# Two-block transformer kernel: the context's load, turn and norm in the second layer's feed-forward stage, a token norm by tiles, parameter rows issued in the first layer's, and another order of the beginning

### What is the reference?

```python
def first_block(x, mem, ...):
    for l in range(DEPTH):                     # DEPTH = 2
        y = hybrid_mixer(x, cos, sin, mix_w_in[l], mix_b_in[l], ...)
        x = layer_norm(ALPHA * x + y, ln1_g[l], ln1_b[l])
        y = memory_cross_attention(x, mem, xa_w_q[l], xa_w_kv[l], xa_w_o[l])
        x = layer_norm(ALPHA * x + y, ln2_g[l], ln2_b[l])
        y = swiglu_ffn(x, ffn_w_in[l], ffn_w_down[l])
        x = layer_norm(ALPHA * x + y, ln3_g[l], ln3_b[l])
    return x

def second_block(x, c, ctx, c_ctx, ...):       # one layer
    csh1, csc1, ... = adaln_params(c_ctx, w_mod, b_mod)
    sh1, sc1, g1, sh2, sc2, g2 = adaln_params(c, w_mod, b_mod)
    hz = modulate(rmsnorm(ctx, norm1), csh1, csc1)
    ctx_st = context_states(hz, w_in, conv_w, ...)      # hz @ part of w_in, delta rule
    h = modulate(rmsnorm(x, norm1), sh1, sc1)
    y, _ = token_mixer(h, w_in, conv_w, ..., ctx_st)    # h @ w_in, conv, delta rule, pooling
    x = x + g1 * y
    h = modulate(rmsnorm(x, norm2), sh2, sc2)
    x = x + g2 * expert_choice_ffn(h, w_router, w_gate, w_up, w_down)
    return rmsnorm(x, norm_f)
```

### Which lines change?

At the beginning the tokens come in two halves and are turned by halves; the memory is loaded behind C_A and C_G and turned inside the first projection. The second block's small rows are issued from the scalar engine's queue. In the first layer the first projection takes C_A's products before C_G's and waits for the parameter rows only afterwards. In the first layer's feed-forward stage the queue issues the second layer's rows, and one ring slot is given back at the last output tile. In the second layer's feed-forward stage the queue loads the context, waiting for the first four hidden products; TensorE turns it and sums its squares between the first half's output tiles; ScalarE and VectorE norm it there. The tokens' RMS sums are taken by token, tile by tile, as the last layer norm's tiles come out, and the next projection waits for one normed tile at a time.

```diff
--- before.py
+++ after.py
...

             sp.dma_start(consts[:, :], A["consts"][:, 0:N_FIRST]).then_inc(const_in, 16)
             sp.dma_start(rope_a.bitcast(I32), A["positions"].broadcast_to([P, S])).then_inc(const_in, 16)
-            sp.dma_start(xload, A["x"][0].rearrange("(t p) d -> p t d", p=P)).then_inc(x_in, 16)
-            sp.dma_start(memload, A["mem"][0].rearrange("(t p) d -> p t d", p=P)).then_inc(x_in, 16)
-            sp.wait_ge(ready, 2)
...
+            for i in range(2):
+                half = slice(i * ST // 2, (i + 1) * ST // 2)
+                sp.dma_start(xload[:, half], A["x"][0].rearrange("(t p) d -> p t d", p=P)[:, half]).then_inc(x_in[i], 16)
...
+            def rows(l):
...
+                sp.wait_ge(rows_used, l + 1)
+                row(PB_CQ, "mix_b_in", 0, 4)
...
+                sp.dma_start(tap_rows[0:TAPS * CT, :],
+                             A["conv_dw_w"][bass.ds(l, 1)].rearrange("a k (t p) -> (a k t) p", p=P)).then_inc(rows_in, 16)
...
                 matrix(C_A, "mix_w_in", CONV0, CW)
-
...
                 matrix(C_G, "mix_w_in", CONV0 + CW, CW)
+                if l == 0:
+                    sp.dma_start(memload, A["mem"][0].rearrange("(t p) d -> p t d", p=P)).then_inc(mem_in, 16)
+
+                if l == 0:
+                    rows(0)
                 matrix(C_QKV, "mix_w_in", 0, CONV0)
...
                     half_no, t, hidden_tile = ffn_chunk(n)
+                    if n == N_FFN + 4 and l + 1 < DEPTH:
+                        rows(l + 1)
+                    if n == N_FFN + 4 and l + 1 == DEPTH:
+                        sp.wait_ge(ffn_mm.sem, ffn_mm.at(l, 4))
+                        sp.dma_start(ctx_in, A["ctx_2"][0].rearrange("(t p) d -> p t d", p=P)).then_inc(ctx_loaded, 16)
...
-            sp.dma_start(ctx_in, A["ctx_2"][0].rearrange("(t p) d -> p t d", p=P)).then_inc(small_in, 16)
...
-            pe.wait_ge(x_in, 32)
-            for f in range(2 * KT):
-                if f >= 4:
-                    pe.wait_ge(turned_out, f - 3)
-                src, n = (xload, ST) if f < KT else (memload, MT)
-                for t in range(n):
-                    mm = pe.transpose(ps[f % 4][:, t * P:(t + 1) * P],
-                                      src[:, t, (f % KT) * P:(f % KT + 1) * P], ident)
+            def turn_x(i):
+
+
+                pe.wait_ge(x_in[i], 16)
+                for g in range(4):
+                    for f in (2 * g, 2 * g + 1):
+                        for t in range(2):
+                            mm = pe.transpose(ps[4 * i + g][:, ((f % 2) * 2 + t) * P:((f % 2) * 2 + t + 1) * P],
...
+                    mm.then_inc(turned, 1)
+
+            def turn_mem(g, bank):
...
+                for f in (2 * g, 2 * g + 1):
+                    for t in range(MT):
+                        mm = pe.transpose(bank[:, ((f % 2) * 2 + t) * P:((f % 2) * 2 + t + 1) * P],
+                                          memload[:, t, f * P:(f + 1) * P], ident)
                 mm.then_inc(turned, 1)
-            pe.wait_ge(turned_out, 2 * KT)
+
+            turn_x(0)
+            turn_x(1)
+            pe.wait_ge(turned_out, 2)

             pe.wait_ge(small_in, 10 * 16)
-            pe.transpose(ps[6][:, 0:P], par_rows[:, :], ident).then_inc(p2_mm, 1)
-            pe.transpose(ps[7][:, 0:P], tap_rows[:, :], ident).then_inc(p2_mm, 1)
+            pe.transpose(ps[0][:, 0:P], par_rows[:, :], ident).then_inc(p2_mm, 1)
+            pe.transpose(ps[1][:, 0:P], tap_rows[:, :], ident).then_inc(p2_mm, 1)
             pe.wait_ge(p2_ev, 2)
             pe.sem_inc(rows_used, 1)
-            pe.wait_ge(cond_ok, 2)
+            pe.wait_ge(turned_out, 8)

...
+                def by_tokens(bank, src, start, stop=None):

                     for j in range(ST):
                         mm = pe.matmul(ps[bank][j * 32:(j + 1) * 32, 0:P], ones[:, 0:32], src[:, j * P:(j + 1) * P],
-                                       start=start, stop=not start)
+                                       start=start, stop=not start if stop is None else stop)
                         say_spent(mm)
                     return mm
...
+                            if k == 0 and wp == rp:
+                                say_spent(mm)
...
+                def turn_parameters():
+                    pe.wait_ge(rows_in, l * (17 * 16) + 17 * 16)
+                    pe.transpose(ps[6][:, 0:P], par_rows[:, :], ident).then_inc(par_mm.sem, 1)
+                    pe.transpose(ps[7][:, 0:P], tap_rows[:, :], ident).then_inc(par_mm.sem, 1)
+
+                if l >= 1:
+                    turn_parameters()
                 arrived(C_A)
-                arrived(C_G)
-                for k in range(KT):
-                    if l >= 1:
+                order = [(j, k) for j in range(2) for k in range(KT)] if l == 0 else [(j, k) for k in range(KT) for j in range(2)]
+                for i, (j, k) in enumerate(order):
+                    if l >= 1 and j == 0:
                         pe.wait_ge(x_ok.sem, x_ok.at(l - 1, 2 * KT + k + 1))
-                    for j in range(2):
-                        mm = pe.matmul(ps[j][:, :], w(C_A + j, 0, KT, CW)[:, k, 0:P], xT[:, k, :], start=(k == 0), stop=(k == KT - 1))
-                        if k == KT - 1:
-                            mm.then_inc(proj_mm.sem, 1)
+                    if j == 1 and k == 0:
+                        arrived(C_G)
+                    mm = pe.matmul(ps[j][:, :], w(C_A + j, 0, KT, CW)[:, k, 0:P], xT[:, k, :], start=(k == 0), stop=(k == KT - 1))
+                    if k == KT - 1:
+                        mm.then_inc(proj_mm.sem, 1)
+                if l == 0:
+                    turn_parameters()
                 pe.wait_ge(par_ev.sem, par_ev.at(l, 2))
                 pe.sem_inc(rows_used, 1)
                 for t in range(1, CT):
...
                         mm.then_inc(proj_mm.sem, 1)
+                    if l == 0 and t == 1:
+                        pe.wait_ge(mem_in, 16)
+                        turn_mem(0, ps[6])
+                        turn_mem(1, ps[7])
+                    if l == 0 and t == 2:
+                        pe.wait_ge(glu.sem, glu.at(l, 1))
+                        turn_mem(2, ps[0])
+                        turn_mem(3, ps[1])
+                        pe.wait_ge(turned_out, 10)
...
+                if l == 0:
+                    pe.wait_ge(turned_out, 12)
                 for n in (0, 1, 4, 2, 3):
...
+                def turn_context(t):
+
+
+                    if 1 <= t <= 4:
+                        g = t - 1
+                        if g == 0:
+                            pe.wait_ge(ctx_loaded, 16)
+                            pe.wait_ge(ffn_ok.sem, ffn_ok.at(l, HALF))
+                        for f in (2 * g, 2 * g + 1):
+                            for i in range(CTX // P):
+                                mm = pe.transpose(ps[2 + g][:, ((f % 2) * 2 + i) * P:((f % 2) * 2 + i + 1) * P],
+                                                  ctx_in[:, i, f * P:(f + 1) * P], ident)
+                        mm.then_inc(ctx_mm, 1)
+                    if t == 6:
+                        pe.wait_ge(ctx_ev, 1)
+                        pe.wait_ge(ctx_acc, 3)
+                        for i in range(2):
+                            mm = pe.matmul(ps[2][:, 0:CTX], ones, squares[:, 0, i * CTX:(i + 1) * CTX], start=(i == 0), stop=(i == 1))
+                        mm.then_inc(n_mm, 1)
+
                 for n in range(N_FFN, SPLIT_CHUNKS):
...
                             pe.wait_ge(ffn_ok.sem, ffn_ok.at(l, t - 3))
+                        if l + 1 == DEPTH and t == HALF + 2:
+                            pe.wait_ge(ctx_ev, 4)
+                            pe.wait_ge(n_std, 1)
...

+                        if n == SPLIT_CHUNKS - 1:
+                            give_back(1)
                         mm = split_product(ps[out_bank[t % 4]], lambda i, k: w_cols(n, i, k * P),
                                            lambda i, k: h_split[i][:, k, :], HALF, hidden_ready)
                         mm.then_inc(res_mm.sem, 2 if n == SPLIT_CHUNKS - 1 else 1)
                         if half_no == 1 and t == 1:
                             shift(2)
-
-                give_back(LAYER_CHUNKS - C_SPLIT + 2)
+                        if half_no == 0 and l + 1 == DEPTH:
+                            turn_context(t)
+
+                give_back(LAYER_CHUNKS - C_SPLIT + 1)
                 norm_sums(2)
-
-
-            pe.wait_ge(x_ok.sem, LAYERS_DONE)
+                if l + 1 == DEPTH:
+
+                    for t in range(KT):
+                        pe.wait_ge(n_sq, 4 + t + 1)
+                        by_tokens(0, squares[:, t % 2, :], t == 0, t == KT - 1).then_inc(n_mm, 1)
+                    pe.wait_ge(n_rec, 1)
+                    spread(1, std[:, 3 * P:4 * P]).then_inc(n_mm, 1)
+
...


-            pe.wait_ge(small_in, 16 * SMALL)
-            for f in range(KT):
-                if f >= 4:
-                    pe.wait_ge(ctx_ev, f - 3)
```

(235 more changed lines are left out.)

64 lines of the change are left out of this document (24 added, 40 removed).

### What did one profiled run look like?

One profiled execution on the slowest core, in us unless ns is written; L12 is line 12 of the kernel. 1 busy time (PEld: TensorE's weight loads), 2 busy tenths in 40 slices (PEclk: granted clock), 3 DMA queues, 4 the chain that ended last, 5 costly groups with the idle time before them and its releaser, 6 DMA issues.

```text
span 2846.6 us, 33443 instructions
## 1 busy us (share of the span) xinstructions
PE 2592.4 (91%) x14370; PEld 1684.8 (59%) x14370; DVE 1247.9 (44%) x1921; ACT 719.9 (25%) x1156; POOL 152.7 (5%) x102
## 2 busy tenths in 40 slices
PE   5998999999998989999999994997888688999997
PEld 3445676888884446767888872563787533444332
DVE  2964446533345963546433343426545522221112
ACT  2153242322221243333222224114221122100101
POOL 0000000000000000000000000700232100000000
PEclk8999999999999999999999997988999898999999
DMA  4234312224322234212334322101000216999997
GB/s 147 79 111 144 107 60 60 74 81 117 87 72 92 85 119 148 89 60 60 89 86 114 87 75 107 60 30 59 3 3 2 90 59 272 421 421 421 421 421 316
DMA packets 243370, 380.54 MB, mean 134 GB/s; under 512 B 21754, under 2 KB 182807, under 8 KB 218519
## 3 DMA queue, kind: packets, MB, share of 16 engines
q1 hardware_dynamic: 243222, 378.41, 37.0%
HBM read 376.28 MB, written 2.10 MB: 133 GB/s over the span
## 4 chain that ended last, share of the span: by engine, by line
PE 80%; DVE 8%; DMA 6%; ACT 3%; issue 1%; SPq 1%; DVEq 0%; ACTq 0%; PEldq 0%
PE banks L996 31%; PE banks L931 9%; PE banks L1675 9%; PE banks L1320 8%; PE banks L1445 4%; PE banks L979 2%; DMA ring<-in_w_up 2%; PE banks L1243 1%; PE banks L1028 1%; PE banks L983 1%; DMA ring<-in_w_gate 1%; PE banks L1621 1%; PE banks L1219 1%; DVE arena L2774 1%; DMA arena<-in_w_up 1%
## 5 line engine op out<-in xcount | busy, mean ns | idle before, releaser
L1920 ACT ACTIVATE w_hi<-ring 128x2048 fp32r<-128x2048 f32 (+1 forms) x100 | 174.6, 1746 | 433.5 <-PE banks L996 433.5
L2387 DVE TENSOR_TENSOR w_lo<-ring,w_hi 128x2048 fp32r<-128x2048 f32 (+1 forms) x96 | 198.6, 2069 | 150.0 <-ACT w_hi L1920 148.7
L996 PE MATMUL banks<-ffn_x_hi,w_hi 128*128 128x512 f32 x640 | 249.0, 389 | 0.0
L996 PE MATMUL banks<-ffn_x_lo,w_hi 128*128 128x512 f32 x640 | 249.0, 389 | 0.0
L996 PE MATMUL banks<-ffn_x_hi,w_lo 128*128 128x512 f32 x640 | 249.0, 389 | 0.0
L2511 DVE SCALAR_TENSOR_TENSOR arena<-arena,taps 128x512 f32<-128x512 f32 x240 | 166.1, 747 | 2.5
L2688 DVE TENSOR_TENSOR squares<-gates,banks 128x512 f32<-128x512 f32 x44 | 30.3, 688 | 281.6 <-PE banks L996 270.8
L1320 PE MATMUL banks<-zT,ring 128*128 128x512 f32 x320 | 144.8, 610 | 7.7 <-issue 6.9
L931 PE MATMUL banks<-xT,ring 128*128 128x512 f32 x320 | 138.7, 593 | 0.0
L996 PE MATMUL banks<-ffn_hidden_hi,w_hi 128*128 128x512 f32 x352 | 137.7, 391 | 0.0
L996 PE MATMUL banks<-ffn_hidden_hi,w_lo 128*128 128x512 f32 x352 | 137.0, 389 | 0.0
(11 more groups left out here) (431 smaller groups left out, 4366.1 us busy)
## 6 DMA issues: line engine op xcount, KB each, us to landing
ring<-in_ffn_w_in SPq DMA_DIRECT2D x88, 512.0 KB, 4.7
ring<-in_w_down SPq DMA_DIRECT2D x30, 1024.0 KB, 23.1
arena<-in_w_gate SPq DMA_DIRECT2D x29, 1024.0 KB, 23.0
arena<-in_w_up SPq DMA_DIRECT2D x29, 1024.0 KB, 22.2
ring<-in_w_gate SPq DMA_DIRECT2D x26, 1024.0 KB, 21.9
ring<-in_w_up SPq DMA_DIRECT2D x26, 1024.0 KB, 22.6
arena<-in_w_down SPq DMA_DIRECT2D x26, 1024.0 KB, 24.9
ring<-in_w_mod SPq DMA_DIRECT2D x24, 1024.0 KB, 7.3
```

What stands on the lines that cost most here:

```text
L996: mm = pe.matmul(bank[:, :], weights(wp, k), rhs(rp, k), start=(k == 0 and wp == rp), stop=(k == n - 1 and wp == 1))
L1920: nc.scalar.activation(hi[:, 0:m], raw[n % 2][:, 0:m], ACT.Copy).then_inc(f_hi.sem, 1)
L2387: ins = V.tensor_tensor(lo[:, 0:m], raw[n % 2][:, 0:m], hi[:, 0:m].bitcast(F32), ALU.subtract)
```

### How long did it take before?

| what | value |
|---|---|
| median of 3 runs | 2849.73 us (2848.05 to 2850.25) |
| profiled execution, its span | 2849.29 us, 2846.6 us |
| busy share: PE, PEld, DVE, ACT, POOL | 91%, 59%, 44%, 25%, 5% |
| chain that ended last, by engine | PE 80%, DVE 8%, DMA 6%, ACT 3%, issue 1%, SPq 1% |
| PE busy, 0 to 40 us | 11.24 us, DMA 238 GB/s |
| PE busy, 860 to 880 us | 7.17 us, granted clock 0.72, DMA 290 GB/s |
| PE busy, 1700 to 1760 us, in thirds | 5.63, 9.85 and 7.39 us, granted clock 0.71, 0.69, 0.74 |
| DMA rate of the best 3.25 us slices in 0 to 30 us | 399 to 414 GB/s |

### Faster or slower?

Faster: a run takes 2.3% less time than it did.

The changed kernel took 2783.41 us (median of 4 runs, 2781.38 to 2784.3) against 2848.89 us for the one before: ratio 0.9769, 95% interval 0.9752 to 0.9786, or 65.5 us less. The profiled span fell from 2846.6 to 2779.6 us, while TensorE's busy time only went from 2592.4 to 2578.7 us.

The account below looks back on a forecast made before the run. TensorE, carrying 80% of the chain, was taken to bound the kernel, with three gaps to shorten: 16 + 9 + 40 - 5 = 60 us less, so 2790 us, 8 times in 10 between 2778 and 2806.

Parts of the forecast that it names:

- What the gaps lose shortens the end: Whole kernel: TensorE works at its pace around three gaps, so time taken out of them should shorten the end.
- strongest rival: Later stages: experts' weight stream takes gains back, entry worth 20 us or less; or convolution does, beginning 10 or less.
- Entry to the second block, minus 40: Second block: projection starts near 1725 us instead of 1765.31, 7 to 8 us after the last layer-norm tile.
- Work added to the feed-forward, plus 5: Second layer's feed-forward: 16 transposes at 3.66 us and two sums, 4.5 us, with small waits 5 us more.
- Beginning, minus 16: First projection: product starts near 18 us, 20 earlier; the memory's 16 transposes take back 3.7 us inside it.
- Step to the second layer, minus 9: Second layer's start: gap was 17.2 us; first normed tile out some 6 us after the sums, C_G some 8.
- Slower if the feed-forward's raw buffers run late: Feed-forward: held-back context load delays two raw buffers, some 2 us at each of 35 chunks, 2865 us; slower 0.02.
- Sum: Whole kernel: the three gaps' savings less the added feed-forward work give 60 us less, so 2790 us.

### Why was the prediction right, and which of its terms were off?

The main cause of the measured 65.5 us is that TensorE stands still less long at three places (the beginning, the step from the first to the second layer, and the entry to the second block), and that the time taken out of them reaches the end nearly in full. With the entry to the second block put back alone the kernel took 37.0 us more, with the beginning put back alone 18.9, with the step between the layers put back alone 8.8: together 64.7 us of the 65.5, where each difference carries some 4 us of noise.

- **What the gaps lose shortens the end.** Right. The strongest rival is that a later stage sets the end and takes a good part back. If the experts' weight stream (421 GB/s) did so, the first of these runs would have shown 20 us or less; if VectorE's convolution did, the second would have shown 10 us or less.
- **Entry to the second block, minus 40.** Right: the stretch from the last feed-forward product to the next projection went from 63.3 to 22.9 us, 40.4 less. Behind the last layer-norm tile it takes 7.0 us (1688.91 to 1695.93), where 7 to 8 were forecast. A kernel that kept the context's work in the feed-forward stage but took the token norm whole, waiting for all eight tiles, had 36.8 us in that stretch and ran 13.6 us longer. So some 27 of the 40 came from taking the context out of the way and 14 from the tile-wise token norm.
- **Work added to the feed-forward, plus 5.** Mis-sized, as it cost 3: from the stage's chain, 341.1 us (1331.94 to 1673.00) instead of 338.2 before. The forecast priced the context's 16 turns (transposes on TensorE) by a row of 3.66 us. That row is the first 16 turns of the tokens at the start of the kernel before, whose matmul records have 421 ns each (median); the same line's turns behind them, from 18.5 us on, have 273. In the feed-forward stage, with the granted clock at 1.00, they have 272 ns, and the 16 took 4 x 0.44 us, the sums 0.86.
- **Beginning, minus 16.** Mis-sized: 18.9 came. The first product starts at 18.66 us, as forecast (near 18), but the way there was another, so that this number is in part luck: C_A, the first chunk of the projection's matrix, was to land near 16 us with the tokens' turns and copies behind it, and it landed near 18.5 us, when the copies had been done since 16.6. The memory's turns, put at 3.7 us by the same slow row, took 2 x 0.87 in a busy stretch. The first product, taken to cost what it cost before, fell from 16.40 to 13.97 us, with a granted clock of 1.00 instead of 0.85. The turns of the parameters and small differences took back 0.9 us, so the first projection ends at 90.24 instead of 109.10 us. The product's 2.4 us are in part luck as well: in three other kernels with the same beginning it took 15.67 or 17.05 us. The beginning was put back only as a whole, so the shares of its parts are read from traces and not from runs.
- **Step to the second layer, minus 9.** About right: the gap went from 17.2 to 7.5 us. The forecast had C_G, the second chunk of the projection's matrix, land last, some 8 us after the last product. It lands 8.2 us after it, where the first weights from it wait 0.40 us, but the start is set just before that by the first normed tile, out after 7.4 us. The first product behind the gap, which the forecast left as it was, went from 15.66 to 13.97 us. Putting the rows back alone cost nothing that the medians show (0.3 us less; 2.7 more at this step in its trace), giving the ring slot back late alone 5.8 us; the slot is the larger part, because the rows then go out ahead of time anyway, under the last output tile.
- **Slower if the feed-forward's raw buffers run late.** It did not happen. Behind the load held back for the context, TensorE works without a wait through the chain of that stage.
- **Sum.** 60 us were forecast, 2790 us, and 65.5 came, 2783.4. In the traces the four terms measure 18.9, 11.4 (with the product), 40.4 and minus 2.9, together 67.8; 4.1 of the 7.8 above the forecast are the two products at a higher granted clock, which it left out. The chain up to the last RMS norm's reciprocal, before the experts, has 69.3 us less (2330.87 to 2261.56), but the profiled spans differ by only 67.0. So a small part of the rival did come: of the 2.3 us lost there, 1.7 fall into one stretch of the experts, between two groups of the same products, which took 57.3 us before and 59.0 after (2627.62 to 2684.92 and 2558.51 to 2617.49), and TensorE's waits for two of the experts' weight loads at its end are 2.6 us instead of 1.1. Why they are longer was not tried, and single executions of one kernel differ by as much (2781.38 to 2784.3).

The windows of the changed kernel around these places (columns: window, its us, PE busy, PE weight loads, DVE, ACT and POOL busy with counts, granted clock, DMA share, GB/s) show the clock:

```profile
841.14:848.65 7.51, 3.88 (x50) 2.74 (x51) 5.04 (x9) 2.15 (x4) 0.00 (x0) 1.00 0.83 285
848.65:862.62 13.97, 13.97 (x33) 6.31 (x34) 6.78 (x12) 5.98 (x9) 0.00 (x0) 1.00 0.41 158
1673.00:1695.93 22.93, 10.84 (x120) 5.96 (x121) 14.46 (x24) 12.68 (x22) 0.00 (x0) 0.65 0.73 246
1695.93:1710.00 14.07, 14.07 (x28) 6.23 (x29) 3.37 (x10) 5.39 (x8) 4.15 (x6) 0.84 0.10 23
```

Through the shortened gap of 7.5 us and the product behind it the granted clock stays at 1.00 (2.4 GHz), where before it was 0.89 in that product (15.66 us). In the gap of 22.9 us, with 10.84 us of small matmuls, it is 0.65, between the levels of 1.2 and 2.4 GHz, and 0.84 in the first 14 us after. So a gap cut to 7.5 us gave back its wait and, in this execution, the slow product behind it too. With the parameter rows put back alone, the gap was 9.4 us with a clock of 1.00 in it, and the product behind it had 0.88.

### What carries over to other kernels?

Look for the stretches in which the busiest engine waits, and for each ask which of the things that it waits for could have been done while it was still busy: here loads, turns and norms of an input that depends on nothing before it. Price work that is moved into a busy stretch by rows from a busy stretch, since 16 turns took 3.66 us at the start of the kernel and some 1.75 in full flow. When several waits end near each other, put them back one by one: of two changes to the step between the layers one was worth most of the time, and the other nothing that the times show once the first was made.

### What did the runs show of the hardware?

The first projection product is the same work, at the same place, in the changed kernel and in the five that differ from it only in later stages. It took 13.97 us in three of the six, 15.67 in two and 17.05 in one, with a granted clock of 1.00 in the fastest, 0.89 in the two and 0.82 in the slowest. The Trainium skill ("TensorE: Matmul & The Clock Gate", "What's actually happening") says that how much of a start runs at the low clock varies from run to run of one kernel. The traces agree, as far as kernels that share this beginning can show it, with up to 3.1 us at one start. More is added later in the first layer: its last feed-forward product ended at 841.14 us in the changed kernel and at 848.13 us in the one with the ring slot given back late, though the two differ only from the last output tile on. Of these 7.0 us, 3.3 stand at the end of the first projection (90.24 and 93.52 us) and the rest comes in stages behind it; from 200 to 300 us the granted clock was 0.96 and 0.93. A single profile should therefore be compared stage by stage, from a start to an end, and not by absolute times.

The small rows went out on ScalarE's queue beside SyncE's big loads, and the DMA engines moved 387 GB/s together from 10 to 18.66 us. The best 0.75 us of the first 30 us reached 424 GB/s, no more than the 431 with SyncE's queue alone before. The Trainium skill ("DMA: Bandwidth & Descriptors", "Rules for kernel authors") says that spreading DMAs over engines saves issue time only and gives no bandwidth. This trace agrees as far as it goes: the second queue moved only 0.33 of the 9.82 MB of these 30 us.
